# Summing an adaLN gate tile on VectorE: a tree of four contiguous additions in place of one strided reduction

## The edit

The strided reduction over the 16 chunks is replaced by four additions that each fold the upper half of the remaining chunks onto the lower half, in place in the raw tile; the last one writes the same [128, 128] piece as before. Three waits of VectorE on its own additions stand between them. The multiply, the matmul and the order of the tiles stay.

```diff
                         link(v.tensor_tensor(raw[s], raw[s], cact[:, :].unsqueeze(2).broadcast_to([P, KT, P]), ALU.mult))
-                        v.tensor_reduce(w_sum[m % HI], raw[s].rearrange("p k c -> p c k"), AX.X, ALU.add).then_inc(split, 1)
+                        for half in (8, 4, 2):
+                            link(v.tensor_tensor(raw[s][:, 0:half, :], raw[s][:, 0:half, :], raw[s][:, half:2 * half, :],
+                                                 ALU.add))
+                        v.tensor_tensor(w_sum[m % HI], raw[s][:, 0, :], raw[s][:, 1, :], ALU.add).then_inc(split, 1)
```

## What the kernel has to compute

```python
c_act = jax.nn.silu(c)                                    # (1, 2048)
mod = c_act @ w_ada[l] + b_ada[l]                         # (1, 6144)
shift, scale, gate = jnp.split(mod, 3, axis=-1)
h = rms_norm(x, norm1_w[l]) * (1.0 + scale[:, None, :]) + shift[:, None, :]
...
x = x + gate[:, None, :] * (merged @ w_out[l])
```

## Where the time went without the edit

| | us |
|---|---|
| time, median of 3 runs | 2101.95 (2101.89 to 2102.82) |
| profiled execution, its own time | 2118.95 |
| span of its slowest core, 7 | 2117.2 |
| spans of the other cores | 2088.8 to 2114.2 |
| TensorE busy | 1853.8 (88%) |
| VectorE busy | 1388.5 (66%) |
| ScalarE busy | 919.0 (43%) |
| L1363, the sum, 16 times | 3.855 to 3.892 each |
| L1362, the multiply before it, 16 times | 2.283 to 2.295 each |
| core 7, from 150 to 310 us: TensorE busy, VectorE busy | 157.90 and 121.71 of 160 |
| core 7, from 600 to 1300 us: TensorE busy | 700 of 700 |

### Its profile

How to read it: one execution, slowest core, us unless ns; L and a number is a source line. 1 busy time by engine, 2 the same in 40 slices (tenths; PEclk the granted TensorE clock), 3 DMA queues, 4 the chain that set the end, 5 groups by cost and what they waited for, 6 DMA issues and landing times.

```text
span 2117.2 us, 31072 instructions; the slowest of 8 cores (2088.8 to 2117.2 us)
## 1 busy us (share of the span) xinstructions
PE 1853.8 (88%) x13478; PEld 1682.5 (79%) x13478; DVE 1388.5 (66%) x1486; ACT 919.0 (43%) x1112; POOL 149.2 (7%) x113
## 2 busy tenths in 40 slices
PE   6999999999999999999999999978999988884002
PEld 5788998889999899999999999867898878884001
DVE  3667788876444455555556776677575667677786
ACT  4443334334433455554454435555656464540010
POOL 3000000000000000000000000000000000006672
PEclk9998889999999999999999999989999877898556
DMA  9975677655555444444445657533344256699998
GB/s 301 306 241 179 201 217 229 227 201 183 188 187 180 178 171 168 161 173 165 159 165 183 229 200 245 195 120 132 128 160 152 107 181 218 214 324 321 338 344 276
DMA packets 60585, 436.36 MB, mean 206 GB/s; under 512 B 6944, under 2 KB 7584, under 8 KB 7840
## 3 DMA queue, kind: packets, MB, share of 16 engines
q1 hardware_dynamic: 50256, 364.40, 50.2%
q0 software_dynamic: 9216, 67.11, 9.3%
q10 hardware_dynamic: 976, 2.85, 0.5%
HBM read 434.07 MB, written 0.26 MB: 205 GB/s over the span
## 4 chain that ended last, share of the span: by engine, by line
PE 74%; DVE 9%; DMA 7%; POOL 4%; ACT 4%; issue 2%; SPq 0%; POOLq 0%; ACTq 0%; DVEq 0%
PE bank L508 25%; PE bank L512 20%; PE bank L511 16%; DVE w_lo L1367 3%; POOL slots L2004 3%; PE bank L517 2%; ACT w_hi L910 2%; DMA slabs<-in_peer_v,slabs 2%; DMA slots<-in_peer_u,slabs 2%; PE bank L516 1%; PE bank L504 1%; POOL slabs L2004 1%; PE bank L775 1%; DMA slots<-in_w_ada 1%; PE bank L785 1%
## 5 line engine op out<-in xcount | busy, mean ns | idle before, releaser
L1367 DVE TENSOR_TENSOR w_lo<-slots,w_hi 128x2048 fp32r<-128x2048 f32 x295 | 673.5, 2290 | 377.1 <-ACT w_hi L910 374.1
L512 PE MATMUL bank<-h_pair,w_lo 128*128 128x256 f32 x3008 | 859.9, 286 | 0.0
L508 PE MATMUL bank<-h_pair,w_hi 128*128 128x512 f32 x1600 | 594.7, 413 | 22.7 <-DVE w_lo L1367 12.7
L512 PEld LDWEIGHTS bank<-h_pair,w_lo 128*128 128x128 f32 x3008 | 589.4, 196 | 0.3
L910 ACT ACTIVATE w_hi<-slots 128x2048 fp32r<-128x2048 f32 x295 | 562.9, 1908 | 30.0 <-DMA slots<-in_w_ada 20.1
L511 PE MATMUL bank<-h_pair,w_hi 128*128 128x256 f32 x2816 | 520.2, 286 | 0.0
L511 PEld LDWEIGHTS bank<-h_pair,w_hi 128*128 128x128 f32 x2816 | 442.7, 194 | 4.6 <-issue 2.7
L508 PEld LDWEIGHTS bank<-h_pair,w_hi 128*128 128x128 f32 x1600 | 314.7, 197 | 99.3 <-issue 15.9
L919 ACT ACTIVATE slabs<-bank,par 128x256 f32<-128x256 f32 x144 | 68.4, 475 | 407.5 <-PE bank L512 407.2
L508 PE MATMUL bank<-branch_pair,w_hi 128*128 128x512 f32 x512 | 180.8, 396 | 0.0
L880 PE MATMUL bank<-masks,ones 128*128 128x512 f32 x20 | 12.4, 772 | 162.0 <-DVE slabs L1935 162.0
(11 more groups left out here) (381 smaller groups left out, 2183.1 us busy)
## 6 DMA issues: line engine op xcount, KB each, us to landing
slots<-in_w_in SPq DMA_DIRECT2D x216, 1024.0 KB, 5.1
slots<-in_w_ada SPq DMA_DIRECT2D x48, 1024.0 KB, 8.2
slots<-in_w_out SPq DMA_DIRECT2D x26, 1024.0 KB, 6.0
slots<-in_w_pb SPq DMA_DIRECT2D x16, 1024.0 KB, 5.0
slots<-in_w_pa SPq DMA_DIRECT2D x16, 1024.0 KB, 5.0
slots<-in_w_query SPq DMA_DIRECT2D x10, 1024.0 KB, 17.1
slabs<-in_w_out SPq DMA_DIRECT2D x6, 1024.0 KB, 8.0
slabs<-in_w_query SPq DMA_DIRECT2D x6, 1024.0 KB, 16.9
```

Source lines behind the costliest of these rows:

```text
L508: mm(bank.rearrange("p (a t) -> p a t", a=2), wh, both[:, :, k, :], start=first, stop=False)
L512: ins = mm(bank[:, 0:T], wl, hi[:, k, :], start=False, stop=last)
L1367: v.tensor_tensor(w_lo[s][:, :, :], raw[s], w_hi[m % HI][:, :, :].bitcast(F32), ALU.subtract).then_inc(split, 1)
```

## Measured

The kernel needs nearly the same time, 0.28% less.

| | before | after |
|---|---|---|
| time, median of 10 runs each | 2101.93 us | 2096.67 us |
| ratio after to before, 95% interval | | 0.9972 (0.9963 to 0.9981) |
| slowest core of the profiled execution | 2117.2 us (core 7) | 2095.7 us (core 2) |
| granted clock of the cores | 0.913 to 0.940 | 0.935 to 0.940 |
| VectorE busy, slowest core | 1388.5 us | 1368.9 us |

The kernel is faster by 0.28%, which is 5.9 us by the ratio (4.0 to 7.8 by its interval); the two medians differ by 5.3 us. The ratio leaves out executions in which the cores of one die were granted a clearly lower clock and ran longer. The two profiled spans differ by 21 us, and most of that is not the change: core 7 before ran at 0.81 of full clock from 150 to 300 us, and no core of the profile after did.

What follows compares the result with a forecast made beforehand. TensorE was taken to bound the kernel where the change acts; removing its 0.71 us rests was to gain 6.5 us, between 4.4 us (core 7) and 8.3 us (core 5), giving 2095.5 us, range 2090 to 2102.

Steps and rivals of the forecast that it cites:

- The size of the tree: Convolution stage, VectorE: four additions of 1.21, 0.68, 0.41 and 0.28 us, about 2.7 us with gaps, replace the 3.89 us sum.
- The sum is worth only TensorE's rest: Convolution stage: the subtraction ends about 1.2 us sooner; TensorE's 0.71 us rest per round goes, the other 0.5 us is slack.
- The number of rounds that pay: Convolution stage: TensorE's waits without the longest count as gain, 4.4 us on core 7 and 8.3 us on core 5.
- Which clock to count with: Convolution stage: slowest timed core lies between core 7 and full-clock core 5, nearer core 5, gaining 6.5 us.
- The four late gate tiles and what follows: Later projection stage: its four gate tiles give nothing, as TensorE never rests; behind the convolution stage the lead carries on.
- The way to a slower kernel: TensorE, packed without rests, gets the lower clock for one more stretch; slowest core ends near 2110 us; chance of slower 0.08.

## Review

### Why the prediction was right, and which term was too large

The main cause of the gain: in the convolution stage TensorE rested some 0.7 us before the first matmul of most rounds, because VectorE went without a pause through the gate tile's multiply and sum, a join and the next tile's subtraction. The tree shortens that chain by 1.16 us, and the rests of the 4th to the 12th round are gone. On core 5 TensorE's waits on the subtraction fell from 10.8 to 3.8 us, and over five cores the stage shrank from 360.2 to 353.7 us, 6.5 us. The time fell from 2101.93 to 2096.67 us.

**The size of the tree.** It was forecast at 2.7 us from pieces of 1.21, 0.68, 0.41 and 0.28 us. They took 1.23, 0.69, 0.42 and 0.29 us, and the whole 2.65 us. The durations of two other instructions of the same kind, at 2048 and 256 elements, were enough to price it.

The Trainium skill, "VectorE: DVE Perf Modes", section "The perf-mode tier table", gives 2293 ns for a tensor_tensor of 2048 fp32 elements. This trace agrees, with 2.29 us for the multiply and 2.29 us for the subtraction.

**The sum is worth only TensorE's rest.** The prediction said that 0.7 us per round are gained by the shorter chain and the other 0.5 us are slack. Three runs show it from both sides. A strided sum over half the chunks, 2.05 us long, let the subtraction start 0.46 us sooner still than the tree did and gained the same, ratio 0.9972. The tree with 0.32 us of useless work added kept its gain, 0.9975. With 1.23 us added, the waits came back (11.9 us on core 5) and the gain was lost, ratio 1.0034 (1.0011 without the two longest of its nine executions), though all was contiguous. So the length of the chain decides, not the way in which the sum reads.

**The number of rounds that pay: the term that was too large.** The prediction took all of core 5's waits but the longest, 8.3 us, as the gain of a core at full clock. Its waits fell by 7.0 us and its stage by 6.4 us. TensorE's waits on the subtraction, us on core 5, by stretches, in four kernels: before, with the tree, with a strided sum over half the chunks, and with the tree lengthened by 1.23 us. "Gate rows" are eleven short VectorE steps, done once behind the second round and no part of the gate tiles:

| us from the start | rounds | before | tree | half, strided | tree, long pad |
|---|---|---|---|---|---|
| 140 to 190 | rest after the 2nd round's gate tile | 0.6 | 0 | 0 | 0.7 |
| 190 to 204 | behind the gate rows | 2.5 | 3.2 | 3.2 | 2.4 |
| 204 to 225 | 3rd | 1.8 | 0.6 | 0 | 1.9 |
| 225 to 480 | 4th to 12th, nine rests | 6.0 | 0 | 0 | 6.9 |

(Core 5 of the half sum had a lower clock for some 4 us behind the gate rows, but the 0 of its third round stands on its cores 3 and 4 at full clock too.) The nine rests of the 4th to the 12th round are gone: 6.0 us. The first one, 0.6 us, was only moved to the gate rows. VectorE's timeline of core 5 before, with a step of the gate rows between the gate tiles' multiplies of the second and the third round:

```profile
175.92 2.28 DVE L1362 TENSOR_TENSOR slots<-slots,cact 128x2048 f32<-128x2048 f32 x1
...
192.16 0.41 DVE L1450 SCALAR_TENSOR_TENSOR g<-g 8x256 f32<-8x256 f32 x1 [2.21 <-ACT g L980]
...
203.44 2.29 DVE L1362 TENSOR_TENSOR slots<-slots,cact 128x2048 f32<-128x2048 f32 x1
```

The same after:

```profile
175.43 2.28 DVE L1362 TENSOR_TENSOR slots<-slots,cact 128x2048 f32<-128x2048 f32 x1
...
184.20 0.43 DVE L1480 TENSOR_TENSOR slabs<-slabs 128x256 f32<-128x256 f32 x1 [1.18 <-issue]
...
191.67 0.41 DVE L1453 SCALAR_TENSOR_TENSOR g<-g 8x256 f32<-8x256 f32 x1 [2.21 <-ACT g L980]
...
202.95 2.28 DVE L1362 TENSOR_TENSOR slots<-slots,cact 128x2048 f32<-128x2048 f32 x1
```

From multiply to multiply it is 27.52 us both times. VectorE wins its time at the gate tile, idles 1.18 us behind the subtraction, and does the gate rows at the old distance. What holds it there is the copy of TensorE's last product by ScalarE (L919), which ends at 184.59 us before and at 184.11 us after, 0.1 us ahead of VectorE's next step both times. All of this stretch lies 0.5 us earlier in the profile after, the copy as well as the multiply ahead of it, so the tree wins nothing there. TensorE comes there 0.7 us sooner and waits 0.7 us longer. In the third round VectorE comes late out of the gate rows, and TensorE's wait at its gate tile was deeper than the rest of the others. The first matmul behind it on core 5, before:

```profile
212.34 0.47 PE L508 MATMUL bank<-h_pair,w_hi 128*128 128x512 f32 x1 [1.76 <-DVE w_lo L1367]
```

After:

```profile
210.69 0.47 PE L508 MATMUL bank<-h_pair,w_hi 128*128 128x512 f32 x1 [0.61 <-DVE w_lo L1370]
```

Here the tree pays its full 1.15 us and 0.6 us stay. So the 8.3 us were too many by the 0.6 us that were moved and the 0.6 us that stayed, which leaves 7.1 us, against 7.0 us by the waits. The stage of core 5 shrank by 6.4 us: by nothing up to the first matmul behind the gate rows (42.86 us from the first round's mark both times), by 1.15 us in the third round, by 5.6 us in the nine rounds behind it, where 6.0 us of rests had stood, and it grew by 0.3 us in the last four. What took back these 0.7 us is not shown.

**Which clock to count with.** The prediction put 6.5 us between the 4.4 us of core 7, which ran at 0.81 of full clock for half the stage, and the 8.3 us of core 5. Both ends rested on an assumption about the timed runs. The profile after has no core under 0.935 over its span, so counting with full clock was the better half of it. The sum came out near the measured 5.9 us because its two ends happen to bracket the 6.4 us of core 5's stage, not because the rounds were counted rightly: that part is luck.

**The four late gate tiles and what follows.** They were forecast to give nothing, and the run with the tree for them alone measured a ratio of 1.000 (0.999 to 1.001). From the last convolution round to the last gate tile it is 733.8 us before, after and in that run to 0.1 us, since TensorE is busy for all of 450 to 1250 us; so the lead of the stage is carried whole up to there. From there to the end a core takes 841 to 858 us before and 842 to 852 us after, and in that spread the lead can be seen only in the times of the whole kernel.

**The way to a slower kernel.** It was that TensorE, packed without its rests, is granted the lower clock for another stretch. The profile after shows no long one: from 150 to 450 us the mean granted clock is 0.99 or more on all cores, and over a core's span it is 0.935 to 0.940. It does show short ones. On four of the eight cores (2, 4, 6 and 7) the granted clock was 0.50 to 0.67 of full in the mean, 1.2 GHz for all or for most of the time, in the 4 us behind TensorE's wait of 3.2 us at the gate rows. The missing rests do not explain this: TensorE had just waited, and in the kernel before the cores 1 and 2 had 0.66 and 0.68 there, behind a wait of 2.5 us. It costs little, as TensorE then has no 0.6 us to wait in the third round: the stage took these four cores 354.2 to 355.6 us and the other four 353.4 to 353.7 us.

### What to carry to other kernels

An instruction of an engine that is not the bottleneck is worth shortening only where the bottleneck's wait ends behind it, and only by that wait: here 0.7 us of the 1.2 us saved per tile in nine rounds and all of it in one, of sixteen tiles. Read one round's timeline of both engines to get the wait, count the rounds in which no other wait of the same round takes the gain back, and expect nothing of places where the bottleneck's window is full. To settle whether the length or the manner of an instruction matters, make the new one as long as the old, and the old one as short as the new.

### What the runs showed of the hardware

The strided reduction took 3.89 us for 2048 elements of a partition and 2.05 us for 1024, about 1.8 ns an element beside a fixed 0.2 us. The contiguous additions took 1.23 us for 1024 and 0.69 us for 512 elements, about 1.05 ns an element. So a tree of 1920 additions beats one reduction over 2048 elements in spite of its four instructions and three waits, and the gap that a wait on the engine's own result left was only some 0.03 us (0.42 us instructions started 0.46 us apart).

It is the stride that makes the reduction slow, as far as the other reductions of the same kernel show. Their rows on core 5 before; the first sums groups of 16 neighbouring elements, the other two read elements 128 bytes apart:

```profile
L1889 DVE TENSOR_REDUCE slabs<-slabs x4: 407/414/421, 1886.0 to 1923.5; 128x16 f32<-128x256 f32 x4
...
L1426 DVE TENSOR_REDUCE same_token<-ident x1: 381/381/381, 35.2 to 35.2; 128x32 f32<-128x128 f32 x1
...
L1845 DVE TENSOR_REDUCE slabs<-slabs x1: 1050/1050/1050, 1851.3 to 1851.3; 128x32 f32<-128x512 f32 x1
```

The contiguous reduction of 256 elements took 0.41 us, as long as an addition of 256 (0.42 us). The strided ones took 0.38 us for 128 elements and 1.05 us for 512, where the additions took 0.29 and 0.69 us. No run has a contiguous reduction of 2048 elements.

The Trainium skill, "VectorE: DVE Perf Modes", section "Rules for kernel authors", calls tensor_reduce the slowest operation of VectorE, to be taken for its basic rate of one element a cycle, and advises to restructure. The advice paid here, but the measurements differ from both parts of the reason, and they decide: the contiguous reduction was as fast as an addition of its size, and the strided one was slower than the basic rate. An estimate by that rate, with the 2293 ns of the page's tier table for 2048 fp32 elements, is 2.29 us, and this reduction took 3.89 us. The Trainium skill, "SBUF — State Buffer", section "Door 1: The DMA port swizzle", says that an access that crosses to a new line of 16 bytes pays a penalty. The reduction reads fp32 elements 512 bytes apart, and the trace agrees, with some 1.8 ns an element against 1.05 ns for contiguous additions.
